# Two buffers of 2,056 columns get 2,112 columns, so that what lies behind them begins at a multiple of 256 bytes

## The chip, the cores and the metric

The kernel runs on one core of a Trainium2 chip. The metric is the device time of one execution in microseconds. The kernel before takes 1463.46 us, the median of three runs (1463.15 to 1465.36).

## What is computed

One sequence of 256 tokens with 1,024 features goes through two blocks, all in 32-bit floating point. The first block is a norm, an input projection, block attention beside a recurrence, an output projection, and a layer that picks 128 rows of two large tables for each token. The second block has two layers, and only this one matters here:

```python
def second_block(x, c, ...):
    for layer in range(DEPTH_2):
        x = even_layer(x, c, ...) if layer % 2 == 0 else odd_layer(x, c, ...)

def even_layer(x, c, ...):
    h = modulate(rms_norm(x, mix_norm), sh_m, sc_m)
    u = h @ w_in
    ...
    x = x + g_m[:, None, :] * (y @ w_out)
    hf = modulate(rms_norm(x, ffn_norm), sh_f, sc_f)
    return x + g_f[:, None, :] * swiglu(hf, ffn_w_gate, ffn_w_up, ffn_w_down)

def swiglu(h, w_gate, w_up, w_down):
    return (jax.nn.silu(h @ w_gate) * (h @ w_up)) @ w_down
```

The even layer mixes with two convolutions and a gated recurrence, the odd layer with attention of 16 heads; both end in the same feed-forward form, with a hidden width of 2,816.

## The kernel before

Activations lie with the features on the 128 partitions: a tensor of 1,024 features and 256 tokens is 8 pieces of 128 x 256. Weights come in units (256 output features of a projection, or 128 hidden features of a feed-forward layer with gate, up and down parts) into a ring of four slots, loaded by the queue of SyncE.

From the second block on, a matmul of 32-bit operands is made of three with split operands. ScalarE copies a weight block of 2,048 columns from the ring into whi, rounded to a shorter format (`split`, line 756), and VectorE subtracts that from the block into wlo (line 1269). There are two such pairs, whi0 with wlo0 and whi1 with wlo1, used in turn. The down weights of a feed-forward unit go the same way into dhi and dlo, 1,024 columns each (lines 787 and 1296). Activations are split too: xh and xl, or xh and yl in the feed-forward layers, yh and yl for the mixed heads, and fh and fl for the 256 columns of a hidden unit (lines 1124 and 1883). TensorE then adds three products into one accumulator: hi with hi, lo with the high weights, hi with the low weights. Line 2113 does that for projections, line 2146 for the values of the attention, lines 2498 and 2653 for the first output units, line 2530 for gate and up (48 matmuls a unit), line 2545 for down (24 matmuls a unit). In line 2530 the three read xh with whi, yl with whi, xh with wlo.

The first unit of each of three stages isn't split: it uses a whole 32-bit activation with one extra column that carries a shift, 8 pieces of 257 columns, which is 2,056 columns. This plain form lies in the memory of yh or xl, under the names plain_yh and plain_xl (line 2076 reads it); that is why yh and xl are longer than 2,048 columns.

During attention, TensorE does sixteen matmuls whose result nobody reads (line 2664): a piece of xh is both the weights and the moving operand, in the same shape and format as the split products.

The buffers of the second block are allocated one after another, in the order fh0, fl0, fh1, fl1, yh, yl, dhi0, dlo0, dhi1, dlo1, xl, whi0, wlo0, whi1, wlo1, sqh, behind xh and a large buffer named second. They share their memory with the arena of the first block, a buffer of 33,536 columns that starts where second starts and holds, among other things, the table rows that are gathered for the tokens.

Of the kernel before, what the change touches and what calls it, by code (L numbers as in the profile page):

```python
# [23 lines left out]
P = 128  # L24
D = 1024
T = 256
KT = D // P
# [124 lines left out]
def build(nc, xT, cols_d, w_d, alibi_d, masks_d, ident_d, tri_d, blk_d, sbmask_d, iota_d, subk_d, rg_d,  # L152
          u_d, v_d, out):
    with ExitStack() as ctx:
        def sb(name, shape, dt=F32):
            return ctx.enter_context(nc.sbuf_tensor(name, shape, dt))
# [117 lines left out]
        second = sb("second", [P, 12544])  # L274


        plain_x = {}
        for n, shape in [(f"{n}{i}", [P, 256]) for i in (0, 1) for n in ("fh", "fl")] + \
                        [("yh", [P, KT * (T + 1)]), ("yl", [P, KT, T])] + \
                        [(f"{n}{i}", [P, 1024]) for i in (0, 1) for n in ("dhi", "dlo")] + \  # L280
                        [("xl", [P, KT * (T + 1)])] + \
                        [(f"{n}{i}", [P, 2048]) for i in (0, 1) for n in ("whi", "wlo")]:
            if n in ("xl", "yh"):
                with nc.sbuf_tensor("plain_" + n, shape, F32) as plain:
                    plain_x[n] = plain[:, :].rearrange("p (k t) -> p k t", t=T + 1)
            tensor = sb(n, shape)
            S[n] = tensor[:, :, :] if len(shape) == 3 else tensor[:, :]
        for n in ("xl", "yh"):
            S[n] = S[n][:, 0:KT * T].rearrange("p (k t) -> p k t", t=T)
        xl = S["xl"]  # L290
# [179 lines left out]
        PLAIN = {UNIT0["ffn0"]: (3, "xl"), UNIT0["qkv"]: (4, "yh"), UNIT0["ffn1"]: (5, "xl")}  # L470
# [2303 lines left out]
```

## Time and profile before

| what | value |
| --- | --- |
| median of three runs | 1463.46 us (1463.15 to 1465.36) |
| the profiled execution, from its first to its last instruction | 1462.8 us |
| TensorE busy | 1345.0 us (92%) |
| VectorE busy | 993.6 us (68%) |
| ScalarE busy | 504.0 us (34%) |
| GpSimd busy | 573.9 us (39%) |

The engines are named PE (TensorE's matmuls), PEld (its weight loads), DVE (VectorE), ACT (ScalarE), POOL (GpSimd) and SP (SyncE). The busy time is a sum over the whole span, which has parts with different limits: the table rows are gathered up to about 820 us, and the second block follows. A matmul's duration in the profile is about 280 ns for 256 columns, but matmuls overlap in the array: how fast they follow each other is read from a piece of the chain of waits (its length through its count).

### The profile page before, as it was taken

How to read it: one execution, taken by the hardware profiler on the slowest of the kernel's cores; microseconds unless marked ns; L12 is line 12 of the kernel's file. 1: busy time of each engine (PE TensorE's matmuls, PEld its weight loads, DVE VectorE, ACT ScalarE, POOL GpSimd, SP SyncE). 2: the span in 40 equal slices, each digit the busy share in tenths (PEclk: the TensorE clock that was granted, in tenths of full speed). 3: DMA queues.
4: the chain of work that ended last, by engine and by line, in shares of the span. 5: the costliest groups of instructions: out<-in, count | busy, mean ns of one | idle time of the engine just before them, and what ended most of it. 6: DMA issues, size and time to landing. Idle time of an engine off the chain costs nothing.

```text
span 1462.8 us, 20294 instructions
## 1 busy us (share of the span) xinstructions
PE 1345.0 (92%) x7640; PEld 1018.6 (70%) x7640; DVE 993.6 (68%) x1771; ACT 504.0 (34%) x876; POOL 573.9 (39%) x620
## 2 busy tenths in 40 slices
PE   9999999998887788777888899999999999999998
PEld 8888985544442223222332499999999997999998
DVE  5998889958485676948454477778877456554544
ACT  2222223131112113311111275544435676644442
POOL 2420277777777777777777201122220000000000
PEclk9999999999999999999999999999999999999999
DMA  9967999999999999999999757598883442355440
GB/s 384 356 226 279 378 415 418 418 419 416 419 419 421 419 419 420 420 420 419 419 420 420 293 204 284 193 337 321 323 298 123 175 149 83 124 210 184 172 172 29
DMA packets 114220, 454.15 MB, mean 310 GB/s; under 512 B 12064, under 2 KB 29616, under 8 KB 101088
## 3 DMA queue, kind: packets, MB, share of 16 engines
q0 software_dynamic: 81616, 297.84, 50.6%
q1 hardware_dynamic: 32528, 155.31, 28.6%
q8 instruction: 45, 0.74, 0.2%
q14 instruction: 31, 0.25, 0.0%
HBM read 452.06 MB, written 1.05 MB: 310 GB/s over the span
## 4 chain that ended last, share of the span: by engine, by line
PE 55%; DMA 16%; POOL 14%; issue 6%; DVE 6%; ACT 2%; SPq 0%; DVEq 0%; POOLq 0%; ACTq 0%
PE psum L2530 15%; POOL arena L680 14%; DMA arena<-v_d,arena 10%; PE psum L2113 8%; PE psum L2545 8%; PE psum L2413 6%; DMA arena<-u_d,arena 4%; PE psum L2045 3%; PE psum L2253 2%; DMA arena<-w_ada 2%; PE psum L2061 2%; PE psum L2146 1%; DVE ring L1318 1%; PE psum L2350 1%; PE psum L2391 1%
## 5 line engine op out<-in xcount | busy, mean ns | idle before, releaser
L2413 PE MATMUL psum<-arena 128*128 128x512 f32 x888 | 434.3, 616 | 93.2 <-DMA arena<-v_d,arena 90.4
L1623 DVE CUSTOM_DVE_ANT_0 arena<-arena,psum 128x1024 f32<-128x1024 f32 x227 | 273.4, 1220 | 171.3 <-DMA arena<-u_d,arena 170.6
L2413 PEld LDWEIGHTS psum<-arena 128*128 128x128 f32 x888 | 153.8, 190 | 331.9 <-DMA arena<-v_d,arena 208.2
L680 POOL DMA_INDIRECT arena<-u_d,arena x227 | 216.1, 952 | 93.2 <-issue 62.3
L680 POOL DMA_INDIRECT arena<-v_d,arena x231 | 217.2, 940 | 70.5 <-issue 58.3
L1269 DVE TENSOR_TENSOR wlo<-ring,whi 128x2048 fp32r<-128x2048 f32 x68 | 155.8, 2292 | 80.7 <-ACT whi L756 80.4
L2530 PE MATMUL psum<-xh,whi 128*128 128x256 f32 x672 | 191.8, 285 | 0.5 <-DVE wlo L1269 0.5
L2530 PE MATMUL psum<-yl,whi 128*128 128x256 f32 x672 | 190.7, 284 | 0.0
L2530 PE MATMUL psum<-xh,wlo 128*128 128x256 f32 x672 | 187.5, 279 | 0.0
L937 ACT ACTIVATE arena<-ident,arena 128x128 f32<-128x128 f32 x247 | 83.8, 391 | 233.4 <-PE psum L2413 117.8
L756 ACT ACTIVATE whi<-ring 128x2048 fp32r<-128x2048 f32 x66 | 125.7, 1904 | 19.6 <-PE psum L2113 15.2
L2530 PEld LDWEIGHTS psum<-xh,wlo 128*128 128x128 f32 x672 | 127.7, 190 | 0.0
L2530 PEld LDWEIGHTS psum<-yl,whi 128*128 128x128 f32 x672 | 127.7, 190 | 0.1
L2530 PEld LDWEIGHTS psum<-xh,whi 128*128 128x128 f32 x672 | 126.3, 188 | 0.8 <-DVE wlo L1269 0.7
L695 POOL DMA_DIRECT2D second<-w_ada x64 | 46.3, 724 | 188.8 <-DVE second L1318 109.6
L2545 PE MATMUL psum<-fh,dhi 128*128 128x256 f32 x352 | 99.3, 282 | 2.8 <-DVE fl L1883 2.8
L2545 PE MATMUL psum<-fh,dlo 128*128 128x256 f32 x352 | 99.1, 282 | 0.0
L2545 PE MATMUL psum<-fl,dhi 128*128 128x256 f32 x352 | 99.0, 281 | 0.0
L1296 DVE TENSOR_TENSOR dlo<-ring,dhi 128x1024 fp32r<-128x1024 f32 x44 | 53.9, 1225 | 61.8 <-ACT dhi L787 61.8
L787 ACT ACTIVATE dhi<-ring 128x1024 fp32r<-128x1024 f32 x44 | 46.7, 1062 | 130.6 <-PE psum L2545 130.6
L2113 PE MATMUL psum<-xh,whi 128*128 128x256 f32 x240 | 69.8, 291 | 0.0
L2545 PEld LDWEIGHTS psum<-fh,dhi 128*128 128x128 f32 x352 | 66.4, 189 | 3.5 <-issue 3.5
(348 smaller groups left out, 2405.6 us busy)
## 6 DMA issues: line engine op xcount, KB each, us to landing
ring<-w_ffn SPq DMA_DIRECT2D x44, 1536.0 KB, 6.8
second<-w_ada POOLq DMA_DIRECT2D x64, 384.0 KB, 6.6
arena<-w_ada SPq DMA_DIRECT2D x50, 384.0 KB, 8.1
ring<-w_inproj SPq DMA_DIRECT2D x14, 1024.0 KB, 9.6
ring<-w_qkv SPq DMA_DIRECT2D x12, 1024.0 KB, 4.8
ring<-w_l0in SPq DMA_DIRECT2D x10, 1024.0 KB, 6.4
arena<-w_peerq SPq DMA_DIRECT2D x7, 1024.0 KB, 9.8
sq<-w_ada SPq DMA_DIRECT2D x14, 384.0 KB, 8.2
```

The source lines that it names most:

```text
L680: g.indirect_dma_start(row_buffer(kind, n), None, u_d if kind == "u" else v_d, bass.IndirectOffsetOnAxis(S["idx"][:, n // SLOTS, n % SLOTS ...
L695: g.dma_start(ada2_slot[i % ADA2_RING].rearrange("p (u c) -> p u c", u=2), ada_weights(1, i)).then_inc(row_in[i % ADA2_RING], 16)
L756: a.activation(r32(S[f"whi{w_buffer(g)}"]), slot(g, 0, 2048), ACT.Copy).then_inc(w_hi, 1)
L787: a.activation(r32(S[f"dhi{j % 2}"]), slot(g, 2048, 3072), ACT.Copy).then_inc(d_hi, 1)
L937: a.activation(S["diag"][:, c % DIAGS, :], ident[:, :], ACT.Copy, scale=S["wts"][:, n // SLOTS, n % SLOTS:n % SLOTS + 1]).then_inc(diag_re ...
L1269: v.tensor_tensor(r32(S[f"wlo{w_buffer(g)}"]), slot(g, 0, 2048), S[f"whi{w_buffer(g)}"], ALU.subtract).then_inc(w_lo, 1)
L1296: v.tensor_tensor(r32(S[f"dlo{j % 2}"]), slot(g, 2048, 3072), S[f"dhi{j % 2}"], ALU.subtract).then_inc(d_lo, 1)
L1623: v.tensor_tensor_reduce(row, row, xrow[n // SLOTS], 1.0, 0.0, ALU.mult, ALU.add, S["act"][:, n // SLOTS, n % SLOTS:n % SLOTS + 1]).then_i ...
L2113: ins = t.matmul(bank[g % 2][:, b * T:(b + 1) * T], w(i, b, k), r32((hi, lo)[j][:, k, :]), start=(b == 0 and k == 0 and i + j == 0), stop= ...
L2413: ins = t.matmul(vacc[tt][:, at], S["diag"][:, c % DIAGS, :], row[:, at], start=(n % SLOTS == 0), stop=(n == LAST_PE[tt]))
L2530: ins = t.matmul(bank[g % 2][:, b * T:(b + 1) * T], r32(w[i][:, b, k, :]), r32((xh, S["yl"])[jj][:, k, :]), start=(b == 0 and k == 0 and i ...
L2545: ins = t.matmul(bank[2 + n // 2][:, 256 * (n % 2):256 * (n % 2) + 256], r32(w[i][:, n, :]), r32(S[f"{('fh', 'fl')[jj]}{u % 2}"]), start=( ...
```

## The change

The tensors yh and xl, and the two views plain_yh and plain_xl that share their memory, get 2,112 columns in place of 2,056. 2,112 is the next multiple of 64 columns, and 64 columns of four bytes are 256 bytes. The views that the instructions use still end at column 2,056 (the plain form) and 2,048 (the split form). Tensors allocated behind yh move up by 224 bytes in each partition, those behind xl by 448. Nothing else differs.

```diff
+        PLAIN = -(-KT * (T + 1) // 64) * 64
         plain_x = {}
         for n, shape in [(f"{n}{i}", [P, 256]) for i in (0, 1) for n in ("fh", "fl")] + \
-                        [("yh", [P, KT * (T + 1)]), ("yl", [P, KT, T])] + \
+                        [("yh", [P, PLAIN]), ("yl", [P, KT, T])] + \
                         [(f"{n}{i}", [P, 1024]) for i in (0, 1) for n in ("dhi", "dlo")] + \
-                        [("xl", [P, KT * (T + 1)])] + \
+                        [("xl", [P, PLAIN])] + \
                         [(f"{n}{i}", [P, 2048]) for i in (0, 1) for n in ("whi", "wlo")]:
             if n in ("xl", "yh"):
                 with nc.sbuf_tensor("plain_" + n, shape, F32) as plain:
-                    plain_x[n] = plain[:, :].rearrange("p (k t) -> p k t", t=T + 1)
+                    plain_x[n] = plain[:, 0:KT * (T + 1)].rearrange("p (k t) -> p k t", t=T + 1)
```

## Rows read from the trace of the kernel before

**Rows 1.** The head of the page: the span and the busy time of each engine.

```profile
span 1462.8 us, 20294 instructions
PE 1345.0 (92%) x7640; PEld 1018.6 (70%) x7640; DVE 993.6 (68%) x1771; ACT 504.0 (34%) x876; POOL 573.9 (39%) x620
```

**Rows 2.** The chain of waits: start and length in us, engine, line, count.

```profile
862.84 31.38 PE psum L2113 x264
...
934.78 2.20 DVE wlo L1269
...
1218.68 2.20 DVE wlo L1269
...
1284.14 5.70 PE psum L2530 x48
...
1298.37 2.84 PE psum L2545 x24
```

**Rows 3.** Busy time by stage: stretch, length, engines' busy us, granted clock, DMA share.

```profile
953.90:1073.60 119.70, 119.70 (x1011) 119.70 (x1010) 96.39 (x99) 49.77 (x56) 30.46 (x43) 1.00 0.90 326
...
1280.00:1452.20 172.20, 171.70 (x1447) 171.53 (x1447) 86.98 (x83) 70.60 (x81) 0.00 (x0) 1.00 0.43 157
```

**Rows 4.** Single lines' instructions, TensorE: count, shortest/median/longest in ns, first and last start.

```profile
L2530 PE MATMUL psum<-xh,whi x672: 277/282/470, 928.4 to 1451.7; 128*128 128x256 f32 x168
L2530 PE MATMUL psum<-yl,whi x672: 276/284/285, 928.7 to 1451.8; 128*128 128x256 f32 x168
L2530 PE MATMUL psum<-xh,wlo x672: 276/279/283, 928.8 to 1451.9; 128*128 128x256 f32 x168
...
L2545 PE MATMUL psum<-fh,dhi x352: 277/281/358, 934.9 to 1457.4; 128*128 128x256 f32 x176
L2545 PE MATMUL psum<-fl,dhi x352: 277/281/286, 935.1 to 1457.5; 128*128 128x256 f32 x176
...
L2664 PE MATMUL psum<-xh x16: 279/282/333, 1208.8 to 1213.9; 128*128 128x256 f32 x16
```

**Rows 5.** The timeline of TensorE: start and length in us, line, operands, count.

```profile
1198.39 0.33 PE L2146 MATMUL psum<-whi,xh 128*128 128x256 f32 x1
1198.56 0.28 PE L2146 MATMUL psum<-whi,xl 128*128 128x256 f32 x1
...
1212.98 1.16 PE L2664 MATMUL psum<-xh 128*128 128x256 f32 x8
```

**Rows 6.** Line 2076, columns as in rows 4: the plain operands of 257 columns.

```profile
L2076 PE MATMUL psum<-plain_xl,ring x64: 377/380/383, 919.9 to 1274.5; 128*128 128x257 f32 x64
...
L2076 PE MATMUL psum<-plain_yh,ring x32: 378/380/383, 1122.2 to 1129.0; 128*128 128x257 f32 x32
```

**Rows 7.** VectorE, groups by line and shape: busy us, mean ns, idle before.

```profile
L1269 DVE TENSOR_TENSOR wlo<-ring,whi 128x2048 fp32r<-128x2048 f32 x68 | 155.8, 2292 | 80.7 <-ACT whi L756 80.4
...
L1296 DVE TENSOR_TENSOR dlo<-ring,dhi 128x1024 fp32r<-128x1024 f32 x44 | 53.9, 1225 | 61.8 <-ACT dhi L787 61.8
...
L1883 DVE TENSOR_TENSOR fl<-second,fh 128x256 fp32r<-128x256 f32 x44 | 18.7, 426 | 21.6 <-ACT fh L1124 21.6
```

**Rows 8.** ScalarE, the same view.

```profile
L756 ACT ACTIVATE whi<-ring 128x2048 fp32r<-128x2048 f32 x66 | 125.7, 1904 | 19.6 <-PE psum L2113 15.2 <-PE psum L2498 3.0 <-PE psum L2653 1.5
...
L787 ACT ACTIVATE dhi<-ring 128x1024 fp32r<-128x1024 f32 x44 | 46.7, 1062 | 130.6 <-PE psum L2545 130.6
...
L1124 ACT ACTIVATE fh<-second 128x256 fp32r<-128x256 f32 x44 | 18.4, 418 | 76.7 <-DVE second L1880 75.4 <-DVE second L1875 1.2
```

**Rows 9.** The DMA issues: destination and source, queue, count, KB each, us to landing.

```profile
ring<-w_ffn SPq DMA_DIRECT2D x44, 1536.0 KB, 6.8
second<-w_ada POOLq DMA_DIRECT2D x64, 384.0 KB, 6.6
...
ring<-w_qkv SPq DMA_DIRECT2D x12, 1024.0 KB, 4.8
```

## The prediction, made before the result

> **What bounds the kernel now.** I read the head of the page first, then the chain of waits, then the table by stage, then the durations of single instructions. The head shows TensorE busy in 92% of a span of 1462.8 us [rows 1]. The change moves only tensors that are written and read from about 840 us on (one, xl, also takes two writes at 600 us), so the place to look is the second block. There the chain of waits is nearly all matmuls: 264 of line 2113 in one piece of 31.38 us, and in the feed-forward stages one piece of 48 gate and up matmuls (5.70 us) after one of 24 down matmuls (2.84 us), for most of the 22 units of each stage [rows 2]. In the table by stage TensorE is busy for all of 119.70 us of the first feed-forward stage and for 171.70 of 172.20 us of the second, at a granted clock of 1.00; VectorE is busy for 96.39 and 86.98 us there and ScalarE for less [rows 3]. So a unit lasts as long as its 72 matmuls: 8.54 us. VectorE and ScalarE have room beside them. They appear in the chain only at the joints: line 1269, the low half of a weight block, stands there five times, first at 934.78 and last at 1218.68 us, with 2.2 to 2.3 us each, about 11 us in all [rows 2].
>
> **The change part by part.** Where the tensors start is not in the profile; it follows from the order and size of the allocations. In the kernel before, fh0 starts at byte 145,152 of a partition, which is 567 times 256, and fh0, fl0, fh1, fl1 and yh all start at a multiple of 256, as do xh, second and arena in front. yh is 8,224 bytes long, 32 over a multiple, so yl, dhi, dlo and xl start 32 bytes past a multiple; xl is as long, so whi, wlo and sqh start 64 past one. With 8,448 bytes each, all of these have offset 0, and lie 224 or 448 bytes higher. ring, hT and sq start 128 past a multiple and stay there.
>
> What is added: no instruction, no wait, no transfer and no byte of work; every operand keeps its shape and its step, since the views stop at the old 2,056 columns. What is removed: nothing. The tensors behind share their memory with the arena of the first block, so the move shifts what lies on what. xl goes from arena columns 21,768-23,815 to 21,824-23,871, over sub-keys and queries that are dead by 600 us, and the first whi and wlo from 23,824-27,919 to 23,936-28,031, which meet the same row buffer (27,136 on) before and after. The end, 227,584 bytes, is within the arena's end at 229,120. So no wait changes its place. What is left is one question: does an instruction run faster or slower when its operands start at a multiple of 256 bytes? The trace has instructions of the same shape at both kinds of starts, so each engine can be priced.
>
> TensorE first. The 4,368 matmuls of 256 columns with split operands are 2,016 of line 2530, 1,008 of line 2113, 192 of line 2146, 48 each of lines 2498 and 2653 (3,312 that read whi and wlo), and 1,056 of line 2545 that read dhi and dlo. The pace is 5.70/48 = 0.1188 us where the weights are at offset 64 and two thirds of the moving operands at 0, one third at 32, and 2.84/24 = 0.1183 us where the weights are at 32 and the moving operands at 0 [rows 2]. There is a control with nothing off: line 2664 multiplies xh by xh, both at offset 0, sixteen times, in the same shape. Its median duration is 282 ns, against 282 for xh with whi, 284 for yl with whi, 279 for xh with wlo and 281 for fh or fl with dhi [rows 4]. Its pace can be read as well: eight last 1.16 us from first start to last end; less the 0.28 us that the last one takes, less the step of 0.17 us that follows the attention product in line 2146 too, 0.71 us are left for six steps, 0.118 us each [rows 5]. So a matmul with everything at a multiple of 256 is no faster than one with an offset. The first-block form of 257 columns says the same: 380 ns with plain_xl at offset 32 and 380 with plain_yh at 0 [rows 6].
>
> I take 0 for TensorE. The bounds: if the 3,312 took the pace of the down matmuls, they would gain 3,312 x 0.0005 = 1.7 us; if the 1,056 took that of gate and up, they would lose 1,056 x 0.0005 = 0.5 us.
>
> VectorE: 2,048 columns in 2292 ns and 1,024 in 1225 make 1.042 ns a column; from 1225, less 768 columns, 256 columns should take 425. The 256 columns of fl, whose three operands all start at offset 0, take 426 [rows 7]. The offsets 32 and 64 have cost nothing. ScalarE: whi at offset 64 takes 1904 ns for 2,048 columns, dhi at 32 takes 1062 for 1,024, so 0.82 ns a column; 256 columns at that rate are 431, and fh at offset 0, reading an operand at offset 0, takes 418 [rows 8]. That is 13 ns better at most, and these copies are on the chain only a handful of times, so both engines together are worth under 0.2 us either way. Should their work grow, the cover is what they leave free in a unit, 8.54 us less the 6.9 us that VectorE uses in the first feed-forward stage (96.39 us over the 14 units of 119.70 us) [rows 3].
>
> Transfers: none lands in a moved tensor. The list of issues names ring, second, arena, sq, hT, cols, ident and the output as destinations; the largest by size land in ring [rows 9]. So their cost is 0, not a hidden one.
>
> One rule speaks against any effect. The rows show equal durations at offsets 0, 32 and 64 [rows 4, 7]. The Trainium skill (SBUF - State Buffer, "SBUF: two separate sides") gives the memory lines of 16 bytes; 32 and 64 are whole numbers of such lines, so by it the sum is 0 as well, and the trace agrees.
>
> The sum: 0 us, with -1.9 to +0.7 as bounds. The profiled execution's span is 1462.8 us, 0.7 under the median of the runs shown, 1463.46; I carry the median: 1463.4 us.
>
> **The rivals.** *An access pays by blocks of 256 bytes (faster).* A row of 1,024 bytes at offset 32 touches five blocks and at 0 four. If that set the pace, a matmul with yl or xl would lose up to a fifth of 0.1188 us, 0.024 us, and there are 3,312/3 = 1,104 of them: 26 us, giving 1437 us. For it speaks only that yl with whi has 284 ns where xh has 282 [rows 4]: at 2 ns that is 2.2 us, which the shorter 279 behind it takes back. Against it speak the control at 282 and the equal 380 of the plain pair [rows 4, 6]. For transfers such a rule is stated: by the Trainium skill (DMA: Bandwidth & Descriptors, "How a descriptor splits into AXI transactions") a descriptor that starts off a multiple of 256 fetches bytes it doesn't use. No transfer here ends in a moved tensor, so no run of this case has shown it. I give the rival 8%, most of it for a fraction of its price.
>
> *Equal starts collide (slower).* After the change whi, wlo, xh, xl and yl all start at the same residue of 256, as do dhi, dlo, fh and fl. If VectorE's two read streams then took turns, lines 1269 and 1296 would last twice as long, 3.52 us more in a unit [rows 7]. The second feed-forward stage hides that: VectorE is busy for 86.98 of 172.20 us, about 4.3 us of a unit [rows 3]. The first doesn't: it has 8.55 - 6.88 = 1.67 us free, so the rival decides from a slowdown of 1.67/3.52 = 47% on, and a doubling costs 1.85 us in some 14 to 18 units, 26 to 33 us, and 11 us at the five joints [rows 2]: about 1503 us. Against it: the low half fl has all three operands at offset 0 today and lies on the line of the others (426 for 425) [rows 7], and the control reads both its operands from one tensor at the common pace [rows 4, 5]. 6%.
>
> *The change doesn't do what it says.* A padded buffer could run into what follows, or a view could keep its old start. The sizes above exclude both, and the time would be 1463 us all the same; I count it with the forecast.
>
> **How the numbers follow.** No change: 86%. Faster by blocks: 8%. Slower by collision: 6%. A measurement of this kernel can tell about 0.2%, 2.9 us, from no change (the three runs lie between 1463.15 and 1465.36). Forecast 1463.4 us. The range takes the lowest run less the 1.9 us and the highest plus the 0.7 us: 1461.2 to 1466.1; it leaves out little beyond the two rivals, some 15%. Faster 0.08, same 0.86, slower 0.06.
>
> **What would show it.** In the profile after, a gate and up piece of 48 should again take 5.70 us and a down piece of 24 should take 2.84; line 1269 should stay at 2292 ns, line 1296 at 1225 and line 756 at 1904; the rows of yl with whi should stay at 284. If yl falls below 280 and the piece of 48 below 5.6 us, the rival by blocks is right. If line 1269 grows past 2.4 us while fl stays, the collision is. If the unit is unchanged and the time moves all the same, the difference must lie ahead of 840 us, where nothing of the change acts, and then I have no explanation.

## The result and the profile after

The changed kernel takes 1468.43 us, the median of six runs (1467.18 to 1470.24), against 1463.31 us of the kernel before in the same comparison: a ratio of 1.003 with a 95% interval of 1.002 to 1.004. It is slower by some 5 us, outside the predicted range of 1461.2 to 1466.1.

The head of the page after; the busy time of TensorE has grown by 5.1 us, and that of VectorE, ScalarE and GpSimd moves by 0.7 us at most [rows 1].

```profile
span 1468.4 us, 20294 instructions
PE 1350.1 (92%) x7640; PEld 1022.9 (70%) x7640; DVE 992.9 (68%) x1771; ACT 504.1 (34%) x876; POOL 573.8 (39%) x620
```

The chain of waits after; every line number is one higher than before.

```profile
838.94 7.23 PE psum L2129 x64
...
864.03 31.66 PE psum L2114 x264
...
1293.61 2.88 PE psum L2546 x24
1296.49 5.76 PE psum L2531 x48
...
1457.77 3.61 PE psum L2546 x30
```

A gate and up piece has gone from 5.70 to 5.76 us, a down piece from 2.84 to 2.88, and 264 projections from 31.38 to 31.66 [rows 2]. These are 120 ns a matmul in all three (31.66/264 = 0.1199), where there were 118.9 and 118.3.

In the views of single lines, after, the durations of the three products have become alike: before, 282, 284 and 279 [rows 4].

```profile
L2531 PE MATMUL psum<-xh,whi x672: 280/283/468, 930.0 to 1457.2; 128*128 128x256 f32 x168
L2531 PE MATMUL psum<-yl,whi x672: 277/283/283, 930.3 to 1457.4; 128*128 128x256 f32 x168
L2531 PE MATMUL psum<-xh,wlo x672: 278/283/283, 930.4 to 1457.5; 128*128 128x256 f32 x168
...
L2546 PE MATMUL psum<-fl,dhi x352: 278/283/283, 936.7 to 1463.1; 128*128 128x256 f32 x176
...
L2665 PE MATMUL psum<-xh x16: 278/282/333, 1212.3 to 1217.4; 128*128 128x256 f32 x16
```

The groups of VectorE and ScalarE after stand where they stood (2292, 426 and 1904 ns before [rows 7, 8]):

```profile
L1270 DVE TENSOR_TENSOR wlo<-ring,whi 128x2048 fp32r<-128x2048 f32 x68 | 155.8, 2291 | 81.1 <-ACT whi L757 81.1
L1884 DVE TENSOR_TENSOR fl<-second,fh 128x256 fp32r<-128x256 f32 x44 | 18.7, 425 | 21.6 <-ACT fh L1125 21.6
L757 ACT ACTIVATE whi<-ring 128x2048 fp32r<-128x2048 f32 x66 | 125.6, 1903 | 20.1 <-PE psum L2114 15.6 <-PE psum L2499 3.0 <-PE psum L2654 1.5
```

For the sum, two lines of the chain of the kernel before:

```profile
837.97 7.15 PE psum L2128 x64
...
1452.21 3.56 PE psum L2545 x30
```

The second block begins 0.97 us later in the profile after (838.94 for 837.97). By the starts of the matmuls that delay is there by 400 us, while the table rows are gathered and before any tensor that moved is used. The last piece of matmuls in the chain ends 5.61 us later (1461.38 for 1455.77). So 4.6 us were lost between, 4.6/4,368 = 1.06 ns for each split matmul. At full measure, 3,312 x 1.06 ns (31.66 less 31.38, over 264) and 1,056 x 1.7 ns (120 less 118.3) would make 5.3 us; short series don't reach the 120 ns, as will be seen.

### The profile page after: what moved, and what is told of

It reads as the page before. It is cut to its first block, busy times and chain, and to the rows that moved or that the text cites. A ratio compares the mean times of both kernels' runs of the same rounds, so it can differ in the third digit from the quotient of the medians.

```text
span 1468.4 us, 20294 instructions
## 1 busy us (share of the span) xinstructions
PE 1350.1 (92%) x7640; PEld 1022.9 (70%) x7640; DVE 992.9 (68%) x1771; ACT 504.1 (34%) x876; POOL 573.8 (39%) x620
## 4 chain that ended last, share of the span: by engine, by line
PE 55%; POOL 15%; DMA 15%; DVE 7%; issue 6%; ACT 2%; SPq 0%; DVEq 0%; ACTq 0%
PE psum L2531 15%; POOL arena L681 15%; PE psum L2114 8%; PE psum L2546 8%; DMA arena<-v_d,arena 6%; PE psum L2414 6%; DMA arena<-u_d,arena 5%; PE psum L2046 3%; PE psum L2254 2%; DMA arena<-w_ada 2%; PE psum L2062 2%; PE psum L2147 1%; DVE ring L1319 1%; DVE arena L1624 1%; PE psum L2351 1%
## 5 line engine op out<-in xcount | busy, mean ns | idle before, releaser
L938 ACT ACTIVATE arena<-ident,arena 128x128 f32<-128x128 f32 x247 | 83.8, 391 | 234.2 <-PE psum L2414 117.9
L788 ACT ACTIVATE dhi<-ring 128x1024 fp32r<-128x1024 f32 x44 | 46.5, 1057 | 134.3 <-PE psum L2546 134.3
```

Of the source, the lines that this page charges most:

```text
L788: a.activation(r32(S[f"dhi{j % 2}"]), slot(g, 2048, 3072), ACT.Copy).then_inc(d_hi, 1)
L938: a.activation(S["diag"][:, c % DIAGS, :], ident[:, :], ACT.Copy, scale=S["wts"][:, n // SLOTS, n % SLOTS:n % SLOTS + 1]).then_inc(diag_re ...
```

## The experiments

**The pace by itself.** This kernel does nothing but series of split-format matmuls; its core is

```diff
+OFFSETS = {"a": 0, "b": 16, "c": 32, "d": 64, "e": 96, "f": 128, "g": 192}
+MOVING = {"a": 0, "c": 32, "d": 64, "f": 128}
...
+            for m in x:
+                for n in w:
+                    for i in range(N):
+                        nc.tensor.matmul(psum[:, 0:256], r32(w[n][:, 128 * (i % 16):128 * (i % 16) + 128]),
+                                         r32(x[m][:, 256 * (i % 8):256 * (i % 8) + 256]), start=(i == 0),
+                                         stop=(i == N - 1), skip_group_check=True)
```

> This kernel leaves out the whole computation and only measures the disputed pace: series of 96 split-format matmuls of 256 columns, weights from seven tensors that start 0, 16, 32, 64, 96, 128 and 192 bytes past a multiple of 256 (wa, wb, wc, wd, we, wf, wg), moving operands from four that start 0, 32, 64 and 128 past one (xa, xc, xd, xf), with no other engine at work. Theory 1, the offset of the weights alone sets the pace: every series with wa has steps of 120 ns after its first few, whatever the moving tensor, and those with wc and wd have a mean of 118 to 119. Theory 2, the offset between weights and moving operand sets it: wa with xa, wc with xc, wd with xd and wf with xf have 120, and wa with xc has 118 to 119. Theory 3, start addresses matter only through VectorE and ScalarE, which read and write the same tensors beside TensorE: all 28 series have one pace, within 0.3 ns.

The timeline of TensorE in this kernel: start and length of a series of 96. Less the 0.28 us of the last matmul, the length is 95 steps.

```profile
25.57 13.33 PE L57 MATMUL psum<-xa,wa 128*128 128x256 f32 x96 [25.57 <-ACT xf L49]
...
50.10 11.52 PE L57 MATMUL psum<-xa,wc 128*128 128x256 f32 x96
61.46 11.05 PE L57 MATMUL psum<-xa,wd 128*128 128x256 f32 x96
...
106.56 11.47 PE L57 MATMUL psum<-xc,wa 128*128 128x256 f32 x96
...
129.38 11.67 PE L57 MATMUL psum<-xc,wc 128*128 128x256 f32 x96
140.89 11.52 PE L57 MATMUL psum<-xc,wd 128*128 128x256 f32 x96
152.24 11.47 PE L57 MATMUL psum<-xc,we 128*128 128x256 f32 x96
...
220.04 11.68 PE L57 MATMUL psum<-xd,wd 128*128 128x256 f32 x96
...
322.65 11.67 PE L57 MATMUL psum<-xf,wf 128*128 128x256 f32 x96
```

Wherever weights and moving operand start at the same residue of 256, the length is 11.67 or 11.68: 119.9 to 120.0 ns a step, at offsets 32, 64 and 128. With both at 0 (wa with xa) the series is the first of the run; it lasts 13.33 us because its first steps are slow, and by its starts the later ones are 120 ns too. The weights' own offset doesn't do it: wa with xc takes 11.47 (117.8 ns). Theory 1 falls, and so does theory 3, since no other engine works here and the paces differ. The difference is what counts: 32 past gives 11.52 both as wc with xa and as wd with xc. But one thing fits no theory on record: a difference of 64 gave 11.05 with xa (113.4 ns) and 11.47 with xc. In the series of a difference of 0 the steps, taken from the starts in the trace, are 119 to 121 ns one after the other once the first few are over. Most series at other differences repeat a pattern of uneven steps instead, and only their mean is a pace.

**Whi and wlo left at 64, all else aligned.** In the changed kernel, xl is made 2,064 columns long:

```diff
-                        [("xl", [P, PLAIN])] + \
+                        [("xl", [P, 2064])] + \
```

> yl, xl, dhi and dlo start at a multiple of 256, whi and wlo 64 bytes past one as in the kernel before. Theory 1 (weights alone): gate and up stay at 118.9 ns a matmul (5.70 us for 48), down goes to 120 (2.88 us for 24), as in the changed kernel; 1463.3 + 1056 x 0.0016 = 1465.0 us. Theory 2 (offset between weights and moving operand): gate and up at 118 to 119, down at 120, the same 1465.0. Theory 4, the low moving operands yl and xl are what costs: gate and up at 120, 5.76 us for 48, about 1468.4 us as in the changed kernel.

Measured: 1459.70 us, ratio 0.9972 (0.9963 to 0.9982): faster than the kernel before. Three pieces of its chain of waits:

```profile
954.03 2.88 PE psum L2546 x24
956.91 5.66 PE psum L2531 x48
...
1246.01 10.88 PE psum L2114 x96
```

Down is at 120 ns, as theories 1 and 2 said: its weights and moving operands are both at 0. Gate and up are at 5.66/48 = 117.9 in most units, and some series run at 10.88/96 = 113.3. No theory had that, and all times on record missed by 5 us or more. Here the difference is 64 in all three products, where the kernel before had 64 for two and 32 for one.

**Whi and wlo aligned, the low operands left at 32.**

```diff
-                        [("yh", [P, PLAIN]), ("yl", [P, KT, T])] + \
+                        [("yh", [P, 2056]), ("yl", [P, KT, T])] + \
...
-                        [("xl", [P, PLAIN])] + \
+                        [("xl", [P, 2104])] + \
```

> whi and wlo start at a multiple of 256; yl, xl, dhi and dlo start 32 bytes past one as in the kernel before. Theory 1 (weights alone): gate and up at 120 ns (5.76 us for 48), down stays at 118.35 (2.84 us for 24): 1463.3 + 3312 x 0.0011 = 1466.9 us. Theory 2 (offset between the two): two thirds of gate and up at 120, one third below: about 119.5 ns, 1465.5 us. Theory 4 (low moving operands): gate and up stay at 118.9, 1463.3 us.

Measured: 1462.82 us, ratio 0.9994 (0.9985 to 1.0004), no difference. From its chain:

```profile
1292.20 5.75 PE psum L2531 x48
1297.95 2.84 PE psum L2546 x24
1300.79 5.64 PE psum L2531 x48
```

Theory 1, which had 120 ns in every unit, is refuted in the kernel too: with the weights at 0 every other unit of the second feed-forward stage is at 5.75/48 = 119.8 and those between at 5.64/48 = 117.5, and the time is that of the kernel before. Theory 2's time, a mean over the three products, is too long by 2.7 us: products with different differences don't add up as a mean. Theory 4's time fits, but its prediction for the run before (120 at gate and up) was wrong.

**The difference in steps of 16 bytes.** The first kernel again, with xa alone, eighteen weight tensors and three beginnings.

```diff
+BEFORE = ((0, 0), (1, 200), (2, 96))
...
+                    for i in range(many):
+                        nc.tensor.matmul(psum[:, 512:512 + columns], r32(w[n][:, 0:128]), r32(x[m][:, 0:columns]),
+                                         start=True, stop=True, skip_group_check=True)
```

> This kernel leaves out the whole computation and only measures the pace by the difference of the start addresses: the moving operand xa at a multiple of 256, eighteen weight tensors at 0, 16, 32, ..., 240 (wa to wp), 320 (wq) and 576 bytes (wr) past one; each series of 96 matmuls three times: straight behind the last, behind one matmul of 200 columns, behind two of 96. Theory 2 in the form that the runs so far leave (the pace is a rhythm that depends on the difference of the starts, and a series locks into one of a few rhythms by how it begins): wa gives 120 ns all three times; wd-like differences of 64 (we) give 113.3 or 117.8, not a value between; 320 and 576 (wq, wr) behave as 64 if only the residue of 256 counts. Rival, the difference alone fixes one pace: each tensor has the same pace in all three passes, and the 117.8 seen beside 113.3 at 64 came from the absolute address.

The timeline, first pass (up to 246 us) and second:

```profile
88.27 11.05 PE L61 MATMUL psum<-xa,we 128*128 128x256 f32 x96
...
190.36 11.36 PE L61 MATMUL psum<-xa,wn 128*128 128x256 f32 x96
...
224.27 11.04 PE L61 MATMUL psum<-xa,wq 128*128 128x256 f32 x96
235.15 11.04 PE L61 MATMUL psum<-xa,wr 128*128 128x256 f32 x96
246.12 11.71 PE L61 MATMUL psum<-xa,wa 128*128 128x256 f32 x96
...
292.11 11.49 PE L61 MATMUL psum<-xa,we 128*128 128x256 f32 x96
```

A series at 64 (we) takes 11.05 one time and 11.49 the next: the same weights, the same moving operand, another beginning. Once the first few are over, its steps are 113.3 or 117.8 on average, nothing between. 320 and 576 (wq, wr) had these same two paces and no other, as the residue of 256 would have it. The rival, one pace for each difference, is refuted. In the last two passes a difference of 0 gives steps with a mean of 120.0 behind the longer first one; in the first its series also holds the slow first steps of the run and can't be read.

**All weights at 64.** If the difference of 64 is good for gate and up, down should get it too. Two fillers between the tensors do that:

```diff
-                        [("yh", [P, PLAIN]), ("yl", [P, KT, T])] + \
+                        [("yh", [P, 2112]), ("yl", [P, KT, T]), ("gap0", [P, 16])] + \
...
-                        [("xl", [P, PLAIN])] + \
+                        [("gap1", [P, 48]), ("xl", [P, 2064])] + \
```

> Low moving operands yl and xl at a multiple of 256, all weights (dhi, dlo, whi, wlo) 64 bytes past one. Theory 2 (difference of the starts, locked rhythms): gate, up and projections as in the run with whi at 64 (113.3 or 117.8 ns a matmul by block), and down at 113.3 or 117.8 too in place of 120: 1459.7 less 1056 x 0.0022 to 0.0067, so 1452.6 to 1457.4 us, faster than the kernel before. Rival (the offset of the weights has no meaning for down, whose moving operands change every unit): down stays at 118 to 120 and the time at about 1459 us.

Measured: 1454.27 us, ratio 0.9929 (0.9912 to 0.9946), within what theory 2 gave: 9 us faster than the kernel before and 14 faster than the changed one. From its chain:

```profile
966.99 2.72 PE psum L2546 x24
...
975.42 2.83 PE psum L2546 x24
978.25 5.65 PE psum L2531 x48
```

Down has left 2.88 for 2.72 (113.3 ns) or 2.83 (117.9), by unit. The units change in the first feed-forward stage; in the second every one but the first has 5.65 and 2.83. Not all of the 9 us is shown to be the pace's: in this profile the last piece of matmuls ends 8.0 us earlier than before, but the second block also begins 2.3 us earlier (835.71 for 837.97), ahead of all split matmuls. That start lies between 835.71 and 839.97 in the seven profiles of the whole kernel. The block itself is 5.8 us shorter. The runs lie between 1449.22 and 1457.01, wider than those of the kernel before, which fits a pace that hangs on how each series begins.

**Around 64.** The series kernel with eighteen differences from 36 to 216 and four beginnings:

```diff
+OFFSETS = {"a": 36, "b": 40, "c": 44, "d": 52, "e": 56, "f": 60, "g": 64, "h": 68, "i": 72, "j": 76, "k": 84, "l": 88, "m": 92, "n": 100, "o": 200, "p": 204, "q": 212, "r": 216}
```

> This kernel leaves out the whole computation: the pace of series of 96 matmuls as before, moving operand at a multiple of 256, weights at 36, 40, 44, 52, 56, 60, 64, 68, 72, 76, 84, 88, 92, 100, 200, 204, 212 and 216 bytes past one (wa to wr in this order; wg is 64), each begun in four ways. It asks whether there is a difference of starts whose rhythm is faster than the mean of 113.3 and 117.8 and doesn't hang on how the series begins. If 113.3 belongs to a stretch of differences around 64, some neighbours (56 to 72) have it in more than half of their series; if it belongs to 64 itself, the neighbours have 117 to 119 in all four.

```profile
75.75 11.07 PE L61 MATMUL psum<-xa,wd 128*128 128x256 f32 x96
86.66 11.47 PE L61 MATMUL psum<-xa,we 128*128 128x256 f32 x96
...
165.48 11.07 PE L61 MATMUL psum<-xa,wl 128*128 128x256 f32 x96
```

113.3 ns belongs neither to a stretch nor to 64 alone. Behind the first steps of each series, 52 (wd), 76 and 88 (wl) had it in all four series, 56 (we) had 117.8 in all four, 36, 84 and 100 had 120. Two differences changed with the beginning: 64 had 113.3 in three series and 117.8 in one, 200 had 120.0 in two and 116.7 in two. So a step of four bytes changes the pace, up or down, with no order that I could read.

**All weights at 88, and at 56.** The last two runs take this into the kernel; the weights become views of two larger tensors:

```diff
-                        [(f"{n}{i}", [P, 1024]) for i in (0, 1) for n in ("dhi", "dlo")] + \
-                        [("xl", [P, PLAIN])] + \
-                        [(f"{n}{i}", [P, 2048]) for i in (0, 1) for n in ("whi", "wlo")]:
+                        [("dw", [P, 4160]), ("xl", [P, PLAIN]), ("ww", [P, 8256])]:
...
+        for at, n in enumerate(("hi0", "lo0", "hi1", "lo1")):
+            S["d" + n] = S["dw"][:, 22 + 1024 * at:22 + 1024 * at + 1024]
+            S["w" + n] = S["ww"][:, 22 + 2048 * at:22 + 2048 * at + 2048]
```

(14 in place of 22 for 56 bytes.)

> All weights (dhi, dlo, whi, wlo, as views of two tensors) start 88 bytes past a multiple of 256, all moving operands at a multiple of 256. In the series alone the difference 88 had 113.3 ns in four of four. Theory 2: gate, up, down and projections (all split matmuls but the 192 of the attention values, where weights and moving operands change places) run at 113.3 in every block, 48 in 5.44 us and 24 in 2.72 us: 1463.3 - 4176 x 0.0054 = 1440.8 us, and the runs lie closer together than with 64. Rival (the series alone don't carry over, since the kernel takes three products in turn and other engines write the weights meanwhile): a mix of 113 to 120 as before, 1452 to 1468 us.

> The same kernel with the weights 56 bytes past a multiple of 256, a difference that had 117.8 ns in four of four series alone. Theory 2: every block at 117.8, 48 in 5.65 us and 24 in 2.83 us: 1463.3 - 4176 x 0.0009 = 1459.5 us. Rival (88 gained by the merged tensors or their place): the same time as with 88.

With 88: 1458.22 us, ratio 0.9957 (0.9935 to 0.9978), and not 1440.8. The chain of this kernel, whose line numbers are two higher than before, has blocks of several paces:

```profile
968.12 2.80 PE psum L2547 x24
...
984.96 2.72 PE psum L2547 x24
...
1060.79 2.88 PE psum L2547 x24
1063.67 5.76 PE psum L2532 x48
...
1287.16 5.60 PE psum L2532 x48
1292.76 2.80 PE psum L2547 x24
```

That is 116.7, 113.3 and 120 ns in the first feed-forward stage. In the second, every unit but the first has 5.60 and 2.80, 116.7 ns: one pace, but one that the difference of 88 never had alone. So the series alone don't carry over, and the time is in the rival's range; which of its two reasons holds, the three products in turn or the other engines, was not tested. The runs are no closer together than with 64 (1449.68 to 1462.39). With 56: 1462.64 us, ratio 0.9995 (0.9984 to 1.0005); in the second feed-forward stage its chain keeps one pace from unit to unit, 117.7 to 117.9 ns, as in the series alone:

```profile
1292.14 5.65 PE psum L2532 x48
1297.79 2.83 PE psum L2547 x24
```

The two kernels differ in 32 bytes of a view's start and not in their tensors, so it isn't the merging that made 88 faster. The time of the second is 3 us above its expectation; 1 us of that are the 192 matmuls of the attention values, where the activation is the weights and the difference has the other sign: by their starts 123.2 ns there for 117.6 before, steps over 140 ns left out. Some of the rest is in the first stage, whose gate and up pieces take 5.65 to 5.75 us: the one of 5.75 begins with a step of 208 ns and has the usual steps behind it. What is left is not explained.

In all four kernels with weights of gate and up at 64, 88 or 56 the units differ in the first feed-forward stage and are alike in the second, behind its first unit. The stages differ in how the units begin, and also in what runs beside TensorE: in the kernel before, GpSimd is busy for 30.46 of 119.70 us and the DMA share is 0.90 in the first, against 0.00 and 0.43 in the second [rows 3]. No run here separates the two.

## Why the prediction was wrong

**The step that failed** is "I take 0 for TensorE", with its bounds of -1.7 and +0.5 us. The term measured +4.6 us in the profile: 4,368 matmuls at 1.06 ns. Two readings led to it.

The first was the control. Line 2664 multiplies xh by xh, both at offset 0, and I read six steps of 118 ns as the pace of aligned operands. They were the beginning of a series. In the first series kernel those with equal starts (xc with wc, xd with wd, xf with wf) take three to seven uneven steps of 116 to 122 ns before they settle at 120; the control, eight matmuls long, ends about there. It also ran twice, and I read only the second time. This is the first:

```profile
1208.78 1.17 PE L2664 MATMUL psum<-xh 128*128 128x256 f32 x8
```

The same working gives (1.17 - 0.28 - 0.17)/6 = 0.120 us here, and by the starts in the trace the last four steps are 120 ns each. So the pace of equal starts stood in the trace of the kernel before, if only for four steps. And 0.01 us, the last digit of such a row, is 1.7 ns in each of six steps: as much as the effect in question. The medians were no help either: durations of overlapping matmuls (279 to 284 ns before, 283 after) hardly show what the pieces of the chain show.

The second was the question itself: whether an offset costs. I priced each operand's start by itself, and the two forms with an offset (118.9 and 118.3) were then no slower than the control. What counts is the difference between the starts of the weights and of the moving operand. Before, it was 64 or 32 in all split matmuls (the other way round in the 192 of the attention values); the change made it 0 in all of them, and 0 gives one of the slowest rhythms that the series showed. The kernel before had no long series in this shape and format with a difference of 0, so the bound should have come from the spread between the forms that were there, in both directions, and not from a short series taken as proof.

**The rivals.** "An access pays by blocks of 256 bytes" is refuted: the operands that touch fewer blocks became slower. "Equal starts collide" had the right sign, but on the wrong engine: VectorE's lines 1269 and 1296 kept their durations to 1 ns. I had looked at TensorE's two reads under that heading and dismissed them by the same control. The chance of 6% for slower was too low: for TensorE the control alone carried it. None of the signs set for the rivals came: the piece of 48 grew (5.76 us) while line 1269 stayed.

**What held.** The change adds no wait and no work, and no transfer is touched. The paces of the runs fit the allocation as worked out. VectorE and ScalarE hardly depend on the residue: between 32 or 64 and 0, lines 1269, 1296 and 756 moved by 1 ns, and line 787 most, from 1062 to 1057 ns. That the feed-forward units are bound by their 72 matmuls held as well: in the profile after, a unit takes 8.64 us (5.76 and 2.88) where it took 8.54.

**The rules.** By the lines of 16 bytes that the Trainium skill gives the memory (SBUF — State Buffer, "SBUF: two separate sides"), the prediction had 0 as well, counting whole lines at 0, 32 and 64. In the series, differences of 32 and 64 have paces of their own (118.3 ns; 113.3 or 117.8), and so do 52 and 56, so counting lines doesn't price this. The Trainium skill (TensorE: Matmul & The Clock Gate, "Step-by-step: what each phase is for") gives weight loads a read port of their own, so that loading doesn't take from the running matmul. By that alone the difference of the starts should mean nothing; measured, it moves the pace between 113.3 and 120 ns with no other engine at work, and the measurement decides.

Why a difference of 0 gives 120 ns, and why 52 and 56 differ, stays open. What is shown, in series that run alone, is that the difference of the starts, to the residue of 256 and down to 4 bytes, together with how a series begins, sets the rhythm. That the loads and the moving reads meet in some part of the memory fits this, but no run here looked at it.

## What to carry to other kernels

Rounding buffers up so that all tensors start alike is not free here: it made all differences 0 and cost 5 us. Where long series of matmuls set the time, measure some differences between the starts of weights and moving operands in the kernel itself: a difference is no gain as such (36, 84 and 100 gave 120 ns as 0 does), and a pace measured alone need not carry over (88). Look at the length of a piece over its count, not at single durations. Here all weights 64 bytes past the moving operands beat both kernels (1454.27 us, 0.9929 of before), with two fillers and xl at 2,064 columns. A control of a few instructions showed the start-up of a series, not its pace; take one as long as the series that it stands for, and read every instance of it.

## What the runs showed that I had not expected

A series of equal matmuls locks into a rhythm, and more than one can belong to the same operands: at a difference of 64, a series alone runs at 113.3 ns or at 117.8, by how it begins, and blocks of the kernel show the same two paces. That may spread the run times: 1449.22 to 1457.01 us in six runs at 64, where the changed kernel, locked at 120, has 1467.18 to 1470.24. It isn't shown, as one execution of each kernel has a profile, and the ten runs at 56 spread nearly as far (1460.06 to 1467.53) though most of that chain keeps one pace.
